# The memory output projection in one piece: PE's order before the feed-forward part

## The chip, the cores and the metric

The kernel runs on all 8 NeuronCores of one Trainium2 chip, as one program on each core and without exchange between them. Each core computes 128 of the 1024 rows of the output: cores 2k and 2k+1 share a block of 256 rows, the even core has its even rows and the odd core its odd rows. Every core reads all weights from memory by itself. The metric is the device time of the slowest core, in microseconds (us). Core 6 is the slowest core of the profiled execution, so the rows below are core 6's unless they say otherwise.

## The reference, cut to what matters

One decoder layer in float32, with a sequence of 1024 rows and a width of 1024. The part that the change touches is the end of the memory attention and the start of the feed-forward part:

```python
h = h + mixed @ w_out[l]
h = h + _memory_attention(_rmsnorm(h, g_mem_q[l]), _rmsnorm(mem, g_mem_kv[l]), w_q_mem[l], w_kv_mem[l], w_o_mem[l])
h = h + _swiglu(_rmsnorm(h, g_ffn[l]), w_ffn_gate[l], w_ffn_up[l], w_ffn_down[l])
return _rmsnorm(h, g_final)
# _memory_attention ends with  o.reshape(B, S, 512) @ w_o;   _swiglu(n) is (silu(n @ w_gate) * (n @ w_up)) @ w_down
```

`w_o` is 512 x 1024, the gate and up matrices are 1024 x 2816, and the down matrix is 2816 x 1024.

## The kernel before, in words

**Three products for one.** A float32 matrix product is made of three products of rounded parts: each operand is split in a part `hi`, rounded to a shorter format, and a part `lo`, the rest. The three are hi times hi, hi times lo and lo times hi. For each unit of weights ACT (ScalarE) writes `hi` from the raw weights (`round_w`, L951; `round_w2`, L956), and DVE (VectorE) then writes `lo` as raw minus `hi` (`rest`, L1198; `rest2`, L1203). PE waits for the first before it starts a unit, and for the second before its third product. An activation is split in the same way after PE has transposed it: `round_turned` on ACT (L1025), then `rest_turned` on DVE (L1243), which also frees the PSUM bank.

**The weights as two streams.** The weights up to the memory output projection come as 72 units of 512 KB. The feed-forward part comes as 33 units of 1 MB (the second stream, `load2`, L521): units 0 and 1 are the first column chunk of the gate matrix, 2 and 3 that of the up matrix, 4 and 5 the second chunk of gate, and so on to unit 21; 22 to 32 are the down matrix. There are nine buffers for them: units 0 and 1 and units 4 and 5 lie in `w2a`, 2 and 3 in `w2b`, 6 to 8 in `w2c`, and unit v reuses the buffer of unit v - 9. All loads are issued by one queue, SP's, in a fixed order, and each waits there for its buffer. Units 6 to 8 wait until the last group of the memory output projection is complete (`group_full` reaches `G_OM[-1] + 1`), since their buffers overlay those of the first stream. Unit v from 9 on waits until PE has used unit v - 9.

**What sets the order.** A list `GROUPS` numbers the steps of PE (a group ends in one PSUM bank; bank = number mod 3 for nearly all). PE, ACT and DVE each loop over the slots s of this list. PE runs group s in slot s; ACT and DVE treat group s - 1 in slot s, and after it they round the weights which the tables `SPLITS` and `SPLITS2` give to that slot. So the list and the table are the order of three engines. `SLOTS_FIRST2` names the slots in which the feed-forward units 0, 1, 2 and 3 are rounded; the later units follow in the order of `AHEAD`.

**Around the change.** After the memory attention, `omt` transposes its output; the groups `om` are the two column halves of the output projection (two units of 512 KB each, L615). DVE's `grow` adds a half to the residual `h` (L1379) and multiplies it by the gain of the next norm into `hg` (L1384). The groups `h2t` transpose the two halves of `hg` (L687) into `u_hi`, `u_lo`, the activations of the feed-forward part. The norm's factor itself comes later, from `square_sum` on ACT, behind which ACT loads the table of the silu function (L1139). `first_chunk` begins the feed-forward part on PE: gate unit 0, the transposes of the second half of `hg`, up unit 2, gate unit 1, up unit 3. In it the products are at L865, and at L908 for the down matrix. PE transposes the hidden chunks (`hidt`, L687) between them.

Of the kernel before, what the change touches and what calls it, by code (L numbers as in the profile page):

```python
# [65 lines left out]
def add_group(name, n_units, again=None):  # L66
    global N_UNITS
    if again is None:
        units = list(range(N_UNITS, N_UNITS + n_units))
        N_UNITS += n_units  # L70
    else:
        units = GROUPS[again][1]
    GROUPS.append((name, units))
    return len(GROUPS) - 1
# [46 lines left out]
G_MV = [add_group("mv", 4)]  # L121
G_QMT = add_group("qmt", 0)
G_MV.append(add_group("mv", 4, G_MV[0]))
G_OMT = [add_group("omt", 0) for _ in range(2)]
G_OM = [add_group("om", 2)]
G_H2T = [add_group("h2t", 0)]
G_OM.append(add_group("om", 2))
G_H2T.append(add_group("h2t", 0))
N_RING1_GROUPS = len(GROUPS)


# [101 lines left out]


LOADS_FIRST2 = (G_MV[0], G_MV[0], EXTRA_LAST_GROUP + 1, EXTRA_LAST_GROUP + 1)
SLOTS_FIRST2 = (G_MV[1], G_OM[0], G_OM[0], G_OM[1])
SPLITS2 = {}
for _v, _s in enumerate(SLOTS_FIRST2):
    SPLITS2.setdefault(_s, []).append(_v)
# [66 lines left out]
def blk(n, size=P):  # L306
    return slice(n * size, (n + 1) * size)
# [9 lines left out]
def build(nc, x_t, x_own, mem_t, positions, gains, gain_rows, weights, weights2, ident_d, rope_d, bias_d, mask_d, out):  # L317
    with ExitStack() as ctx:
# [138 lines left out]
        def mem_bank(c):  # L457

            return ps[:, (7, 3)[c], :]

        T_GROUPS = [G_OBT, G_OAT, *G_MIXT, *G_H1T, *G_OMT, *G_H2T] + [
            G_FF[("hidt", c)] for c in range(len(FF_CHUNKS) - 1)] + [G_LAST_HIDT]

        def turned_to(g):
# [5 lines left out]
            if g in G_OMT:  # L470
                c = G_OMT.index(g)
                return t_hi[:, blk(c, 2), :], t_lo[:, blk(c, 2), :], NM
            for pair, hi, lo in ((G_MIXT, t_hi, t_lo), (G_H1T, u_hi, u_lo), (G_H2T, u_hi, u_lo)):
                if g in pair:
                    c = pair.index(g)
                    return hi[:, blk(c, 4), :], lo[:, blk(c, 4), :], HALF
            c = T_GROUPS.index(g) - T_GROUPS.index(G_H2T[1]) - 1
            n = FF_CHUNKS[c][1] // P
# [5 lines left out]
        def _(sp):  # L484
# [15 lines left out]
            def load2(v):  # L500
# [10 lines left out]
                elif v < SLOTS2:  # L511

                    sp.wait_ge(group_full, G_OM[-1] + 1)
                else:
# [63 lines left out]
        def _(pe):  # L578
# [111 lines left out]
            def wait_turned(g):  # L690

                wait_evacuated(pe, g)
# [76 lines left out]
            def main(g):  # L769
# [56 lines left out]
                elif name == "out":  # L826
                    def split(j, n):
                        if g == G_OUT[0] and n == 0 and j in (0, 2):
                            wait_turned(G_MIXT[j // 2])
                    weight_moves(g, to, view(t_hi, slice(0, P)), view(t_lo, slice(0, P)), before=split)  # L830
                elif name in ("h1t", "h2t"):
                    c = (G_H1T if name == "h1t" else G_H2T).index(g)
                    pe.wait_ge(hg_ready, c + 1 + 2 * (name == "h2t"))
# [10 lines left out]
                elif name == "om":  # L844
                    def split(j, n):
                        if g == G_OM[0] and n == 0:
                            wait_turned(G_OMT[j])
                    weight_moves(g, to, view(t_hi, slice(0, P)), view(t_lo, slice(0, P)), before=split)

            def ffn_unit(kind, c, j):  # L850

                g = G_FF[(kind, c)]
                w = FF_CHUNKS[c][1]
                units = FF_UNITS[(kind, c)]
                v = units[j]
                per_unit = KT // len(units)
                _, w_lo_v, w_hi_v = unit2(v)
                if j == 0:
                    open_bank(g)
                pe.wait_ge(w2_rounded, v + 1)  # L860
                for n, (a, wt) in enumerate(((u_hi, w_hi_v), (u_lo, w_hi_v), (u_hi, w_lo_v))):
                    if n == 2:
                        pe.wait_ge(w2_rest, v + 1)
                    for m in range(per_unit):
                        ins = pe.matmul(bank_of(g)[:, 0:w], a[:, j * per_unit + m, :], wt[:, blk(m, w)],  # L865
                                        start=(j == 0 and n == 0 and m == 0),
                                        stop=(v == units[-1] and n == 2 and m == per_unit - 1))
                ins.then_inc(group_full if v == units[-1] else w2_used, 1)

            def first_chunk():  # L870

                wait_turned(G_H2T[0])
                ffn_unit("gate", 0, 0)
# [63 lines left out]
        def _(act):  # L937
# [132 lines left out]
            def square_sum(n, parts):  # L1070

                for g in parts:
                    wait_evacuated(act, g)
                step(act.activation(square_of[:], h[:], ACT.Square, scale=D ** -0.5, accum_out=norm[:, n, 0:1]))
                inverse_rms(n, eps[:])
# [36 lines left out]
            for s in range(VB_FIRST, N_RING1_GROUPS + 1):  # L1112
# [24 lines left out]
                if g == G_H2T[1]:  # L1137
                    square_sum(1, G_OM)
                    act.preload_act_table(ACT.Silu)  # L1139
# [42 lines left out]
        def _(dve):  # L1182
# [187 lines left out]
            def grow(g, bank, row):  # L1370

                pair = G_OUT if row == 0 else G_OM
                c = pair.index(g)
# [221 lines left out]
```

## Time and profile before

| | |
|---|---|
| runs of the kernel before | 470.85, 472.99 and 478.8 us, median 472.99 us |
| the profiled execution | 470.21 us, of which the span of core 6 is 468.4 us |
| spans of the eight cores | 456.3 to 468.4 us |
| PE, DVE, ACT busy | 433.3, 305.6, 261.8 us (93%, 65%, 56% of the span) |
| chain that ended last | PE 68%, DMA 11%, DVE 11%, ACT 5% |
| moved by DMA | 82.01 MB, 175 GB/s in the mean |

A share of busy time is a mean over the whole span. The page's second part cuts the span into 40 slices: from the 30th slice on the DMA engines are near 90% busy in almost every slice until shortly before the end, while they rest in many slices before. So what a row says of one stage doesn't hold for the next one.

### The profile page before, as it was taken

To read this page: it belongs to the slowest core of one execution; us is meant where nothing else is said; L and a number is where in the kernel's file an instruction comes from. 1 tells how busy PE (TensorE), PEld (TensorE's weight loads), DVE (VectorE), ACT (ScalarE), POOL (GpSimd) and SP (SyncE) were. 2 spreads that over 40 slices of the span, in tenths; PEclk is the share of its full clock that TensorE was granted. 3 is DMA by queue.
4 is the path that set the end of the run, shared out by engine and by line. 5 is a ranking of instruction groups with operands and counts; after the bars stand their busy time and mean duration, and the time that the engine had idled before them with its cause. 6 is when DMAs were issued, how large, how long until landed. Compare 5 with 4: busy or idle time off the path is not lost.

```text
span 468.4 us, 5415 instructions; the slowest of 8 cores (456.3 to 468.4 us)
## 1 busy us (share of the span) xinstructions
PE 433.3 (93%) x2112; PEld 354.6 (76%) x2112; DVE 305.6 (65%) x335; ACT 261.8 (56%) x300; POOL 0.2 (0%) x4
## 2 busy tenths in 40 slices
PE   1999999999999999999999799998895999997994
PEld 0888788778777878897887577787674888877883
DVE  2992335477734544896834966988646599888692
ACT  4952484435553555553635559758455687667661
POOL 0000000000000000000000000000000000000000
PEclk9999999999999999999999799999998999998998
DMA  7960147241100032134317469698938799999931
GB/s 201 314 198 0 43 137 225 85 141 52 45 1 0 1 114 74 46 106 146 127 45 228 141 203 317 181 352 275 327 86 323 243 326 326 344 339 339 350 156 45
DMA packets 18488, 82.01 MB, mean 175 GB/s; under 512 B 2432, under 2 KB 2688, under 8 KB 14112
## 3 DMA queue, kind: packets, MB, share of 16 engines
q1 hardware_dynamic: 18464, 81.68, 53.4%
q8 instruction: 17, 0.28, 0.2%
q14 instruction: 7, 0.06, 0.1%
HBM read 80.68 MB, written 0.52 MB: 173 GB/s over the span
## 4 chain that ended last, share of the span: by engine, by line
PE 68%; DMA 11%; DVE 11%; ACT 5%; issue 3%; DVEq 0%; SPq 0%; ACTq 0%
PE ps L615 19%; PE ps L597 12%; PE ps L865 9%; PE ps L731 7%; DMA w_raw<-weights_in 7%; PE ps L908 7%; PE ps L646 5%; DMA w2a_raw<-weights_in 4%; PE ps L679 4%; DVE w_lo L1198 3%; PE ps L664 2%; ACT w_hi L951 2%; PE ps L687 2%; DVE e L1294 1%; DVE wx_lo L1198 1%
## 5 line engine op out<-in xcount | busy, mean ns | idle before, releaser
L1198 DVE TENSOR_TENSOR w_lo<-w_raw,w_hi 128x1024 fp32r<-128x1024 f32 x61 | 72.8, 1222 | 47.4 <-ACT w_hi L951 47.0
L951 ACT ACTIVATE w_hi<-w_raw 128x1024 fp32r<-128x1024 f32 x61 | 62.1, 1050 | 15.4 <-DMA w_raw<-weights_in 15.4
L1203 DVE TENSOR_TENSOR w2a<-w2a_raw,w2a 128x2048 fp32r<-128x2048 f32 x16 | 36.5, 2289 | 11.5 <-ACT w2a L956 11.5
L615 PE MATMUL ps<-w_hi,n_hi 128*128 128x512 f32 x112 | 36.7, 408 | 0.0
L615 PE MATMUL ps<-w_hi,n_lo 128*128 128x512 f32 x112 | 34.9, 392 | 0.0
L615 PE MATMUL ps<-w_lo,n_hi 128*128 128x512 f32 x112 | 34.8, 391 | 0.0
L956 ACT ACTIVATE w2a<-w2a_raw 128x2048 fp32r<-128x2048 f32 x16 | 30.4, 1916 | 7.5 <-DMA w2a_raw<-weights_in 7.5
L597 PE MATMUL ps<-n_hi,w_hi 128*128 128x512 f32 (+1 forms) x128 | 29.5, 372 | 0.0
L597 PE MATMUL ps<-n_hi,w_lo 128*128 128x512 f32 (+1 forms) x128 | 28.2, 362 | 0.0
L597 PE MATMUL ps<-n_lo,w_hi 128*128 128x512 f32 (+1 forms) x128 | 28.2, 362 | 0.0
L1291 DVE SCALAR_TENSOR_TENSOR e<-z,e 128x1024 f32<-128x1024 f32 x8 | 9.8, 1226 | 24.2 <-ACT e L1040 24.2
L597 PEld LDWEIGHTS ps<-n_lo,w_hi 128*128 128x128 f32 x128 | 23.2, 188 | 2.5
L597 PEld LDWEIGHTS ps<-n_hi,w_lo 128*128 128x128 f32 x128 | 23.2, 188 | 2.5
L615 PEld LDWEIGHTS ps<-w_hi,n_lo 128*128 128x128 f32 x112 | 21.4, 191 | 4.6
L615 PEld LDWEIGHTS ps<-w_lo,n_hi 128*128 128x128 f32 x112 | 21.3, 190 | 4.5
L615 PEld LDWEIGHTS ps<-w_hi,n_hi 128*128 128x128 f32 x112 | 20.7, 193 | 4.7 <-issue 1.2
L597 PEld LDWEIGHTS ps<-n_hi,w_hi 128*128 128x128 f32 x128 | 22.5, 188 | 2.3
L731 PE MATMUL ps<-w_hi,n_hi 128*128 128x512 f32 x48 | 14.5, 424 | 10.5 <-ACT w_hi L951 10.5
L1203 DVE TENSOR_TENSOR w2c_lo<-w2c_raw,w2c_hi 128x2048 fp32r<-128x2048 f32 x9 | 20.4, 2290 | 4.3 <-ACT w2c_hi L956 4.3
L1307 DVE COPY p_t<-ps 128x512 f32<-128x512 f32 (+1 forms) x16 | 9.9, 619 | 19.8 <-PE ps L664 19.8
L865 PE MATMUL ps<-w2a,u_hi 128*128 128x512 f32 x80 | 20.7, 389 | 0.0
L1044 ACT ACTIVATE z<-z 128x1024 f32<-128x1024 f32 x8 | 8.5, 1061 | 20.8 <-DVE z L1295 20.8
(228 smaller groups left out, 856.9 us busy)
## 6 DMA issues: line engine op xcount, KB each, us to landing
w_raw<-weights_in SPq DMA_DIRECT2D x61, 512.0 KB, 6.1
w2a_raw<-weights_in SPq DMA_DIRECT2D x16, 1024.0 KB, 15.0
w2c_raw<-weights_in SPq DMA_DIRECT2D x9, 1024.0 KB, 16.8
w2b_raw<-weights_in SPq DMA_DIRECT2D x8, 1024.0 KB, 16.5
wx_raw<-weights_in SPq DMA_DIRECT2D x11, 512.0 KB, 8.9
x_f<-x_t_in SPq DMA_DIRECT2D x8, 512.0 KB, 12.6
gain_r<-gain_rows_in SPq DMA_DIRECT2D x3, 512.0 KB, 9.1
mem_f<-mem_t_in SPq DMA_DIRECT2D x1, 1024.0 KB, 6.2
```

The costliest lines, as they stand in the source:

```text
L597: ins = pe.matmul(to, w[:, blk(k)], mv(k), start=(n == 0 and k == 0), stop=(n == 2 and k == KT - 1))
L615: ins = pe.matmul(to, a(j * per_unit + m), w[:, blk(m, HALF)], start=(j == 0 and n == 0 and m == 0), stop=(u == units[-1] and n == 2 and m ...
L646: ins = pe.matmul(bank[:, 0:hi - lo], q[rows, t, :], k[rows, t, lo:hi], start=True, stop=True)
L679: ins = pe.matmul(ps[:, 7, 0:HD], p_t[:, i % 2, 4 * c + m, :], v[:, n, blk(hd, HD)], start=(n == 0), stop=(n == blocks - 1))
L731: ins = pe.matmul(bank_of(g), a[:, k, blk(g)], w[:, blk(m, HALF)], start=(k == 0 and n == 0), stop=(last and n == 2))
L865: ins = pe.matmul(bank_of(g)[:, 0:w], a[:, j * per_unit + m, :], wt[:, blk(m, w)], start=(j == 0 and n == 0 and m == 0), stop=(v == units[ ...
L908: ins = pe.matmul(ps[:, 3 + c, :], a[:, 2 * j + m, :], wt[:, m * D + c * HALF:m * D + (c + 1) * HALF], start=(j == 0 and n == 0 and m == 0 ...
L951: act.activation(hi, raw, ACT.Copy).then_inc(w_rounded, 1)
L956: act.activation(hi, raw, ACT.Copy).then_inc(w2_rounded, 1)
L1198: dve.tensor_tensor(lo, raw, hi.bitcast(F32), ALU.subtract).then_inc(w_rest, 1)
L1203: dve.tensor_tensor(lo, raw, hi.bitcast(F32), ALU.subtract).then_inc(w2_rest, 1)
L1307: dve.tensor_copy(p_t[:, i % 2, 4:4 + n, :].rearrange("p n q -> p (n q)"), ps[:, 6, 0:n * P]).then_inc(pt_dve, 1)
```

## The change

PE's order becomes: both halves of the output projection, then the transposes of the first half of `hg`, then `first_chunk` as before. The units 2 and 3 of the feed-forward part, which ACT and DVE rounded in the slots of the first and the second half of the projection (with unit 1 ahead of 2), move behind the transposes of the first and the second half of `hg`. Unit 1 stays in its slot. SP's order of loads is the same.

```diff
-G_OM = [add_group("om", 2)]
-G_H2T = [add_group("h2t", 0)]
-G_OM.append(add_group("om", 2))
-G_H2T.append(add_group("h2t", 0))
+G_OM = [add_group("om", 2) for _ in range(2)]
+G_H2T = [add_group("h2t", 0) for _ in range(2)]
 N_RING1_GROUPS = len(GROUPS)
...
-SLOTS_FIRST2 = (G_MV[1], G_OM[0], G_OM[0], G_OM[1])
+SLOTS_FIRST2 = (G_MV[1], G_OM[0], G_H2T[1], N_RING1_GROUPS)
```

The line numbers of the kernel after are 2 lower. On PE, at the transposes of the first half of `hg` (each row of the projection is two products of one unit, L615), before:

```order
L615 MATMUL ps<-w_hi,t_lo 128x512 x2
L615 MATMUL ps<-w_lo,t_hi 128x512 x2
L687 MATMUL ps<-ident,hg 128x128 x4
L615 MATMUL ps<-w_hi,t_hi 128x512 x2
L615 MATMUL ps<-w_hi,t_lo 128x512 x2
```

and now:

```order
L613 MATMUL ps<-w_hi,t_hi 128x512 x2
L613 MATMUL ps<-w_hi,t_lo 128x512 x2
L613 MATMUL ps<-w_lo,t_hi 128x512 x2
L685 MATMUL ps<-ident,hg 128x128 x4
L863 MATMUL ps<-w2a,u_hi 128x512 x4
L863 MATMUL ps<-w2a,u_lo 128x512 x4
```

The transposes of `hg` stood between the two halves of the projection, six rows of products on either side, and stand behind all twelve now, directly ahead of the first product of gate unit 0.

On DVE, from the rests of the attention's transposed output (`t_lo`) on, before:

```order
L1243 TENSOR_TENSOR t_lo<-ps,t_hi 128x256 x2
L1203 TENSOR_TENSOR w2a<-w2a_raw,w2a 128x2048
L1203 TENSOR_TENSOR w2b<-w2b_raw,w2b 128x2048
L1379 TENSOR_TENSOR h<-h,ps 128x512
L1384 TENSOR_TENSOR hg<-h,gain_r 128x512
L1243 TENSOR_TENSOR u_lo<-ps,u_hi 128x512
L1203 TENSOR_TENSOR w2b<-w2b_raw,w2b 128x2048
L1379 TENSOR_TENSOR h<-h,ps 128x512
L1384 TENSOR_TENSOR hg<-h,gain_r 128x512
L1243 TENSOR_TENSOR u_lo<-ps,u_hi 128x512
```

and now:

```order
L1241 TENSOR_TENSOR t_lo<-ps,t_hi 128x256 x2
L1201 TENSOR_TENSOR w2a<-w2a_raw,w2a 128x2048
L1377 TENSOR_TENSOR h<-h,ps 128x512
L1382 TENSOR_TENSOR hg<-h,gain_r 128x512
L1377 TENSOR_TENSOR h<-h,ps 128x512
L1382 TENSOR_TENSOR hg<-h,gain_r 128x512
L1241 TENSOR_TENSOR u_lo<-ps,u_hi 128x512
L1201 TENSOR_TENSOR w2b<-w2b_raw,w2b 128x2048
L1241 TENSOR_TENSOR u_lo<-ps,u_hi 128x512
L1201 TENSOR_TENSOR w2b<-w2b_raw,w2b 128x2048
```

The rests of units 2 and 3 (`w2b`) stood ahead of the two `grow` steps, and stand each behind a rest of `u_lo` now. On ACT, from the roundings of the attention's output (`t_hi`) on, before:

```order
L1025 ACTIVATE t_hi<-ps 128x256 x2
L956 ACTIVATE w2a<-w2a_raw 128x2048
L956 ACTIVATE w2b<-w2b_raw 128x2048
L1025 ACTIVATE u_hi<-ps 128x512
L956 ACTIVATE w2b<-w2b_raw 128x2048
L1025 ACTIVATE u_hi<-ps 128x512
L1074 ACTIVATE square_of,norm<-h 128x1024
L1078 ACTIVATE norm<-norm,eps 128x1
L1079 ACTIVATE norm<-norm 128x1
L1139 ACT_TABLE_LOAD
L956 ACTIVATE w2a<-w2a_raw 128x2048 x2
```

and now:

```order
L1023 ACTIVATE t_hi<-ps 128x256 x2
L954 ACTIVATE w2a<-w2a_raw 128x2048
L1023 ACTIVATE u_hi<-ps 128x512
L954 ACTIVATE w2b<-w2b_raw 128x2048
L1023 ACTIVATE u_hi<-ps 128x512
L1072 ACTIVATE square_of,norm<-h 128x1024
L1076 ACTIVATE norm<-norm,eps 128x1
L1077 ACTIVATE norm<-norm 128x1
L1137 ACT_TABLE_LOAD
L954 ACTIVATE w2b<-w2b_raw 128x2048
L954 ACTIVATE w2a<-w2a_raw 128x2048 x2
```

The rounding of unit 2 is behind the first `u_hi` now, and that of unit 3 is behind the table load.

## Rows read from the trace of the kernel before

**Rows 1.** Spans and mean granted TensorE clock of two cores of a pair.

```profile
core 6: 468.4 us, clock 0.978
core 7: 459.7 us, clock 0.985
```

**Rows 2.** Chain of work that ended last: start us, us, what ran.

```profile
355.36 2.28 DVE w2b L1203
357.64 0.61 DVE h L1379
...
358.28 0.70 DVE hg L1384
...
406.23 18.53 DMA w2a_raw<-weights_in
...
424.78 1.93 ACT w2a L956
...
429.02 0.61 DVE hid_lo L1243
```

**Rows 3.** Timeline, 350 to 372 us: start us, us, instruction, [idle before, releaser].

```profile
353.57 0.61 PE L615 MATMUL ps<-w_lo,t_hi 128*128 128x512 f32 x2
...
359.02 1.12 PE L687 MATMUL ps<-ident,hg 128*128 128x128 f32 x4 [4.84 <-DVE hg L1384]
...
360.18 0.60 ACT L1025 ACTIVATE u_hi<-ps 128x512 fp32r<-128x512 f32 x1 [5.26 <-PE ps L687]
360.67 1.90 ACT L956 ACTIVATE w2b<-w2b_raw 128x2048 fp32r<-128x2048 f32 x1
...
360.81 0.69 DVE L1243 TENSOR_TENSOR u_lo<-ps,u_hi 128x512 fp32r<-128x512 f32 x1 [1.84 <-ACT u_hi L1025]
...
363.79 1.07 PE L865 MATMUL ps<-w2a,u_hi 128*128 128x512 f32 x4
...
366.51 0.60 PE L687 MATMUL ps<-ident,hg 128*128 128x128 f32 x4
...
367.15 0.60 ACT L1025 ACTIVATE u_hi<-ps 128x512 fp32r<-128x512 f32 x1 [4.58 <-PE ps L687]
...
369.37 1.28 ACT L1139 ACT_TABLE_LOAD   x1
```

**Rows 4.** Timeline of SP's queue: start us, us, loads of the feed-forward units.

```profile
348.06 1.29 SPq L521 DMA_DIRECT2D w2a_raw<-weights_in  x2
363.99 1.28 SPq L521 DMA_DIRECT2D w2c_raw<-weights_in  x3
```

**Rows 5.** Stretches of core 6: us, engines' busy us, clock, DMA share, GB/s.

```profile
356.00:361.60 5.60, 2.58 (x8) 2.24 (x9) 3.63 (x4) 1.43 (x2) 0.00 (x0) 0.76 0.99 412
361.60:365.00 3.40, 3.40 (x15) 2.79 (x14) 2.40 (x2) 0.97 (x1) 0.00 (x0) 0.89 0.04 17
365.00:367.00 2.00, 2.00 (x13) 1.68 (x12) 1.19 (x2) 0.00 (x0) 0.00 (x0) 1.00 0.62 111
...
371.00:424.70 53.70, 53.13 (x256) 44.34 (x255) 46.65 (x27) 39.97 (x27) 0.00 (x0) 1.00 0.99 333
```

**Rows 6.** One stretch of core 7, same columns.

```profile
356.00:360.50 4.50, 4.50 (x18) 3.60 (x18) 3.36 (x4) 1.48 (x1) 0.00 (x0) 0.85 0.09 16
```

**Rows 7.** Timeline of PE on core 4, and its stretch behind that row.

```profile
336.87 1.99 PE L743 MATMUL ps<-km,qm 128*128 128x256 f32 x8 [1.71 <-DVE qm L1314]
...
336.80:341.00 4.20, 4.13 (x18) 3.50 (x19) 1.82 (x6) 1.90 (x7) 0.00 (x0) 1.00 0.56 238
```

**Rows 8.** The same row and stretch of core 6.

```profile
337.53 2.92 PE L743 MATMUL ps<-km,qm 128*128 128x256 f32 x8 [2.06 <-DVE qm L1314]
...
337.50:342.40 4.90, 4.87 (x15) 3.91 (x16) 1.88 (x5) 2.12 (x7) 0.00 (x0) 0.65 0.39 161
```

**Rows 9.** Timeline of core 6: PE's last long wait.

```profile
429.76 0.63 PE L687 MATMUL ps<-ident,hid 128*128 128x128 f32 x4 [2.45 <-DVE hid_lo L1243]
```

## The prediction

> **What bounds the kernel now.** I read the spans of the cores first. Core 6 ends last at 468.4 us; its neighbour core 7 ends at 459.7 [rows 1]. So what counts is the end of a slow core, and I follow core 6.
>
> Next comes the chain of work that ended last, read where the change lies. At 355.36 DVE makes the rest of feed-forward unit 2, for 2.28 us; only then does it add the first half of the projection to h (0.61) and make hg (0.70) [rows 2]. The timeline shows who waits for it: PE's last product of that half starts its pair at 353.57 and is done at 353.57 + 0.61 = 354.2, and PE then stands idle for 4.84 us until hg is there [rows 3]. The second half of the projection, which needs nothing of hg, stands behind the transposes and waits too.
>
> Third, I ask whether a gain there arrives at the end. Later in the same chain stands one long piece of DMA, 18.53 us from 406.23, then ACT's rounding of that unit at 424.78, and the rest of a hidden chunk at 429.02 [rows 2]. The unit that lands at 424.8 is unit 23, the second one of the down matrix: ACT has it ahead of the hidden chunk's rounding, DVE has its rest ahead of the chunk's rest, and PE's next transposes wait for that bank. PE loses 2.45 us there, and from 429.76 it runs without a stall to its end [rows 9]. From 429.76 to the end of the span, 468.4, are 38.6 us which move as one piece. So the end of core 6 hangs on the landing of unit 23, not on PE's progress before it: in 371 to 424.7 the 16 DMA engines are 99% busy at 333 GB/s [rows 5], which is 1.049 MB / 333 = 3.15 us for each 1 MB unit, while PE uses a unit in 366.51 - 363.79 = 2.72 us [rows 3]. The feed-forward part is bound by its loads on this core.
>
> Fourth, then, SP's queue and the DMA stretches. Units 4 and 5 are issued at 348.06; units 6 to 8 wait for the end of the projection and are issued at 363.99 [rows 4]. The engines run out of work before that: 17 GB/s in 361.6 to 365.0, and 111 GB/s in the 2 us after it [rows 5]. This hole in the load stream is what the projection's late end costs.
>
> **The change part by part.** Nothing is added or removed; instructions change places on PE, DVE and ACT, and SP's order stays.
>
> *The projection in one piece.* The second half's 12 products follow at 354.2 and take the 2.72 us of 12 warm products of the same size [rows 3], so the projection ends at 356.9, and units 6 to 8 are issued then: 363.99 - 356.9 = 7.1 us earlier. At 356.9 the engines are still busy with units 4 and 5 (412 GB/s until 361.6) [rows 5], so there is no hole any more. Against a steady 333 GB/s the hole lost 3.4 x (333 - 17) + 2.0 x (333 - 111) = 1520 KB, which are 4.6 us of the stream. That is the gross gain for every later landing.
>
> *What the pair takes back.* In 356 to 361.6 core 6 moves 412 GB/s instead of its usual 333 [rows 5], and that is when core 7 moves nothing (16 GB/s in 356 to 360.5: core 7's own hole) [rows 6]. The change closes core 7's hole too. Core 6 then has 333 instead of 412 for 5.6 us and loses 5.6 x 79 = 442 KB, or 1.3 us. Net: 4.6 - 1.3 = 3.3 us. The Trainium skill, HBM Reference, Specifications, states this rule, and it speaks against the change's full gain: the two cores of a pair share the bandwidth of one memory domain, one alone streams at about 425 GB/s, and with both streaming each gets about 358. The trace agrees on the first figure (412) and has less than the second (333). By the page's share the take-back would be an estimated 5.6 x (412 - 358) / 358 = 0.8 us, and the sum 0.5 us better.
>
> *PE, ACT and DVE on the way to gate unit 0.* On DVE unit 1's rest ends at 355.4, where unit 2's began [rows 2]; h and hg of the first half take 0.61 + 0.70 and are there at 356.7, before PE ends the projection. Those of the second half follow at 356.9 and end at 358.3. PE transposes hg from 356.9 for 0.60 (the warm row at 366.51); ACT's u_hi takes 0.60, to 358.2; DVE's u_lo, behind the second hg, 0.69, to 359.0 [rows 3]. Gate unit 0 starts at 359.1 instead of 363.79, 4.7 us earlier. The idle time of 4.84 shrinks to some 1.6 us while u_hi and u_lo are made.
>
> *The clock behind that wait.* After 1.71 us of idle PE core 4 kept a granted clock of 1.00 [rows 7]; after 2.06 us core 6 had 0.65 [rows 8], and after the 4.84 us it had 0.76 in 356 to 361.6 [rows 5]. A wait of 1.6 us lies nearest to core 4's, so I take none. At worst it costs what it cost before: transposes and second half took 363.79 - 359.02 = 4.77 us against 0.60 + 2.72 warm [rows 3], 1.5 us. Those are PE's, and they are covered by the load stream.
>
> *Units 2 and 3.* Unit 2 is rounded behind the first u_hi, from 358.2 for 1.90, and its rest takes 2.28, to 362.4; PE reaches its third product of that unit at about 364.0, so this costs nothing. Unit 3's rounding moves behind the table load. From the second u_hi to the table load's end are 369.37 + 1.28 - 367.15 = 3.5 us [rows 3]; with u_hi at 362.5 the table is there at 366.0, unit 3's hi at 367.9 and its rest at 370.2. PE wants them at 367.7 and 369.5, and loses some 0.7 us. So PE is about 4.0 us ahead of its old times from there, 2.5 if the clock falls. ACT does the units 4 to 8 without a pause behind that, 4.7 - 1.9 = 2.8 us earlier than before, which is no later than PE or the landings need them.
>
> *What is late next.* PE comes to its last long wait 4.0 us earlier, unit 23 lands 3.3 us earlier, so that wait grows from 2.45 to about 3.2 us, and PE's restart and all behind it move by 3.3 us.
>
> **The sum.** The profiled execution took 470.21 us, 1.8 us more than its span. 470.21 - 3.3 = **467.0 us** (rounded up). This execution is the lower edge of the runs shown: their median, 472.99, is 2.8 us above it. Bounds of the main term: with the ramp of 365 to 367 kept, the hole gives 3.4 x 316 / 333 = 3.2, less 1.3, so 1.9 us; with nothing taken back, 4.6 us. Own range of this case: 465.6 to 468.3.
>
> **The rivals.**
> *A, more than that.* If the clock does fall at gate unit 0, PE comes only 2.5 us earlier, its wait for unit 23's chunk shrinks to 2.45 - 3.3 + 2.5 = 1.7 us, and behind a wait of 1.71 us the clock stayed at 1.00 [rows 7]; PE then runs the first units behind 429.76 warm and saves up to the 1.5 us that a fall costs. With nothing taken back this is 470.21 - 4.6 - 1.5 = 464.1 us. For it: the waits lie close to the edge. Against: it needs two things to fall together.
> *B, next to nothing.* The pair of cores moves the same bytes at one shared rate, and the stretches of 412 GB/s already use most of what the other core leaves. If the take-back is as large as the hole, the end stays: 470 us. Against it: 412 is far from twice 333, so a hole wastes bandwidth of the pair.
> *C, slower.* Both cores of each pair now stream from the same moment on. If their shared rate falls, unit 23 lands later: from 363 on, 18 units must land, 18 x 3.15 = 56.7 us at 333 GB/s. The 3.3 us are gone when the rate falls by 6%, below 314 GB/s; at 305 the same bytes take 61.9 us, 5.2 more, and the time is 470.21 + 1.9 = 472.1 us. Against it: in 371 to 424.7 both already stream, at 333 GB/s [rows 5].
> That the order is not what the words say is no rival: the rows of PE, DVE and ACT above show it.
>
> **How the numbers follow.** My forecast has a chance of 0.60, A 0.15, B 0.17, C 0.08. The predicted time is 467.0 us. Runs of the kernel before spread from 470.21 to 472.99 without the highest, so the changed kernel's median may lie up to 2.8 us above its profiled run; with A's 464.1 below and this above, the range is 463.8 to 470.8, which leaves out some of B, C and the far side of A. A difference of 2%, 9.4 us, is about what a measurement of this kernel can tell from no change. None of the cases reaches it from the profiled run; against the median, 463.5 would, close to A's end. Faster by over 2%: 0.06. Within 2%: 0.90. Slower by over 2%: 0.04, C with a much lower rate.
>
> **What would show it.** In the trace after: PE's wait ahead of the first transposes of hg gone, and one of about 1.6 us ahead of the first gate product; units 6 to 8 issued about 7 us earlier against the projection's first half; no stretch of empty DMA engines on core 6 after unit 2's issue, and about 333 GB/s in 356 to 361.6; gate unit 0 4.7 us earlier relative to that first half; unit 23's landing 3.3 us earlier; PE's last long wait still there and longer by up to 1 us. I am wrong if the hole stays (the load waits for something else), if the landing of unit 23 moves by less than 2 us although the hole is gone (B, C), or if another core with another bound becomes the slowest.

## The result, and the profile after

The changed kernel takes 467.17 us in the median of its runs, the kernel before 472.99 beside it. The measured ratio is 0.9907, with an interval of 0.9885 to 0.9929: of some 470.5 us that is 4.4 us less, 3.3 to 5.4. The prediction's range holds the time, 0.2 us from its 467.0, and the change is within 2%. The profiled execution of after took 467.7 us, that of before 470.21. Times are medians of all executions. The ratios leave out executions in which one half of the chip was slowed against the other by a lower granted TensorE clock, and runs marked 0.81 below had a lower clock in the feed-forward part on half of the cores or more in every execution, like the kernel before beside them, and decide nothing.

The spans of the cores, core by core, show the first difference [rows 1]. Now it is core 7 that ends last, and its neighbour ends 9.9 us earlier:

```profile
core 6: 456.0 us, clock 0.991
core 7: 465.9 us, clock 0.981
```

The timeline of core 7 around the change (start us, us, engine, line, instruction, in brackets the idle time ahead of it and what ended it; lines are two lower than before). It answers to [rows 3]:

```profile
351.72 0.71 PE L613 MATMUL ps<-w_hi,t_hi 128*128 128x512 f32 x2 [0.29 <-DVE t_lo L1241]
...
356.81 0.61 PE L613 MATMUL ps<-w_lo,t_hi 128*128 128x512 f32 x2
...
357.37 0.66 PE L685 MATMUL ps<-ident,hg 128*128 128x128 f32 x4
...
359.53 1.19 PE L863 MATMUL ps<-w2a,u_hi 128*128 128x512 f32 x4 [1.51 <-DVE u_lo L1241]
...
365.24 1.28 ACT L1137 ACT_TABLE_LOAD   x1
...
366.54 1.92 ACT L954 ACTIVATE w2b<-w2b_raw 128x2048 fp32r<-128x2048 f32 x1
...
368.51 1.20 PE L863 MATMUL ps<-w2b,u_hi 128*128 128x512 f32 x4
...
370.84 1.20 PE L863 MATMUL ps<-w2b,u_hi 128*128 128x512 f32 x4 [0.21 <-DVE w2b L1201]
371.64 0.88 PEld L863 LDWEIGHTS ps<-w2a,u_hi 128*128 128x128 f32 x4
371.88 1.08 PE L863 MATMUL ps<-w2a,u_hi 128*128 128x512 f32 x4
```

The projection runs as one piece from 351.72 to 357.4, and the transposes of hg follow with no idle time named ahead of them, where 4.84 us stood. The two cores that ended last stood at slightly different times, so from here on I measure from the projection's first product (351.72 on core 7 of after, 351.2 on core 6 of before). Gate unit 0 starts 359.53 - 351.72 = 7.8 us behind it; before it was 12.6.

The loads, in the timeline of SP's queue on core 7 (same columns), and the stretches of core 7 (us; busy us of PE, PEld, DVE, ACT, POOL; clock; DMA share; GB/s). They answer to [rows 4, 5]:

```profile
357.46 1.52 SPq L519 DMA_DIRECT2D w2c_raw<-weights_in  x3
```

```profile
356.00:361.60 5.60, 4.09 (x20) 3.00 (x19) 4.36 (x6) 2.40 (x2) 0.00 (x0) 1.00 1.01 315
361.60:365.00 3.40, 3.40 (x19) 2.81 (x18) 1.87 (x2) 1.93 (x4) 0.00 (x0) 1.00 1.01 320
365.00:367.00 2.00, 2.00 (x11) 1.65 (x10) 0.00 (x0) 1.95 (x3) 0.00 (x0) 1.00 1.05 348
...
371.00:422.20 51.20, 50.18 (x241) 41.77 (x242) 46.59 (x27) 37.67 (x26) 0.00 (x0) 1.00 1.00 338
```

Units 6 to 8 are issued 5.7 us behind the projection's start, not 12.8. The hole is gone: 320 and 348 GB/s where 17 and 111 stood. The first stretch pays for part of it, with 315 GB/s in place of 412. And the granted clock is 1.00 (2.4 GHz) through all of them, behind the 1.51 us of idle time too.

Where the gain arrives is read in the chain of work that ended last (start us, us, what ran), which answers to [rows 2], and in the timeline of PE on core 7, which answers to [rows 9]:

```profile
402.97 19.24 DMA w2a_raw<-weights_in
422.23 1.92 ACT w2a L954
424.18 2.29 DVE w2a L1201
426.47 0.61 DVE hid_lo L1241
```

```profile
418.67 1.22 PE L863 MATMUL ps<-w2b,u_hi 128*128 128x256 f32 x8 [1.02 <-ACT silu L1157]
...
427.21 0.63 PE L685 MATMUL ps<-ident,hid 128*128 128x128 f32 x4 [2.53 <-DVE hid_lo L1241]
427.60 1.80 PE L906 MATMUL ps<-w2a,hid_hi 128*128 128x512 f32 x4
429.20 1.91 PE L906 MATMUL ps<-w2a,hid_lo 128*128 128x512 f32 x4
```

The chain still ends through the landing of unit 23, the rounding and the rest of a hidden chunk behind it. Measured from the projection's start, that landing stood at 424.78 - 351.2 = 73.6 us and stands at 422.23 - 351.72 = 70.5: 3.1 us earlier. PE still waits there, 2.53 us, and from its restart at 427.21 to the end are 465.9 - 427.21 = 38.7 us (38.6 before). From the projection's start to the end, the slow core of the four pairs took 117.75 us in the mean before and takes 114.6 now: 3.1 less, the same as the landing.

### The profile page after: what moved, and what is told of

Read it like the earlier page. It is cut to its first block, busy times and chain, and to the rows that moved or that the text cites. A ratio compares the mean times of both kernels' runs of the same rounds, so it can differ in the third digit from the quotient of the medians.

```text
span 465.9 us, 5415 instructions; the slowest of 8 cores (456.0 to 465.9 us)
## 1 busy us (share of the span) xinstructions
PE 433.2 (93%) x2112; PEld 353.7 (76%) x2112; DVE 305.2 (66%) x335; ACT 262.1 (56%) x300; POOL 0.2 (0%) x4
## 4 chain that ended last, share of the span: by engine, by line
PE 67%; DMA 12%; DVE 11%; ACT 6%; issue 4%; DVEq 0%; SPq 0%; ACTq 0%
PE ps L613 19%; PE ps L595 12%; PE ps L729 8%; DMA w_raw<-weights_in 7%; PE ps L863 7%; PE ps L906 7%; PE ps L644 5%; DMA w2a_raw<-weights_in 4%; PE ps L677 4%; DVE w_lo L1196 3%; PE ps L662 2%; ACT w_hi L949 2%; PE ps L685 1%; DVE e L1292 1%; DVE wx_lo L1196 1%
## 5 line engine op out<-in xcount | busy, mean ns | idle before, releaser
L1201 DVE TENSOR_TENSOR w2b<-w2b_raw,w2b 128x2048 fp32r<-128x2048 f32 x8 | 18.2, 2288 | 6.5 <-ACT w2b L954 6.4
```

The lines of the kernel that those rows point to most:

```text
L1201: dve.tensor_tensor(lo, raw, hi.bitcast(F32), ALU.subtract).then_inc(w2_rest, 1)
```

## The experiments

Two theories were to be told apart. **L** (loads): the gain comes from closing the hole in the load stream, and arrives through unit 23's landing. **P** (PE): it comes from the idle time of PE that is gone, through gate unit 0 starting earlier.

### PE's order alone

The changed kernel, with the rounding of units 2 and 3 put back where it was:

```diff
-SLOTS_FIRST2 = (G_MV[1], G_OM[0], G_H2T[1], N_RING1_GROUPS)
+SLOTS_FIRST2 = (G_MV[1], G_OM[0], G_OM[0], G_OM[1])
```

> PE's new order alone: both halves of the projection run in one piece, but units 2 and 3 are rounded in the slots of the two halves as before, so DVE still makes the rest of unit 2 (2.28 us) ahead of h and hg, and that of unit 3 between the two halves. Units 6 to 8 are issued about 7 us earlier, as in the change, while gate unit 0 starts only about 0.5 us earlier than before (363.3 instead of 363.8 against the same start of the projection). Theory L (the end hangs on the landing of unit 23, which moves with the hole in the load stream): unit 23 lands 3.3 us earlier, PE's long wait of 2.45 us at the hidden chunk nearly goes, since PE comes only 0.5 us earlier, and with the wait the fall of the clock behind it goes (1.5 us): about 466 us, as good as the whole change or up to 1 us better. Rival P (the gain is PE's idle time of 4.84 us): gate unit 0 is hardly earlier, so about 470 us, no change.

It ran first on a chip at 0.81 in the feed-forward part: 485.68 us beside 486.66. The same kernel was then run again on another chip:

> PE's new order alone, once more, on a chip where the feed-forward part runs at a granted clock near 1.00: on the first chip that part ran at 0.81, a unit took PE longer than its load, and PE was the bound. At full clock theory L (the end hangs on unit 23's landing) has this kernel at 465 to 467 us against some 470.5 before, although gate unit 0 starts hardly earlier. Rival P (PE's idle time is the gain) has it at 470 us, no change.

There it took 467.37 us beside 471.32, ratio 0.9934 (0.9905 to 0.9963). The timeline of core 6, its slowest, and three of its stretches:

```profile
355.83 1.62 SPq L519 DMA_DIRECT2D w2c_raw<-weights_in  x3
...
358.68 0.66 PE L685 MATMUL ps<-ident,hg 128*128 128x128 f32 x4 [2.87 <-DVE hg L1382]
...
362.81 2.08 PE L863 MATMUL ps<-w2a,u_hi 128*128 128x512 f32 x4 [3.47 <-DVE u_lo L1241]
...
427.75 0.60 PE L685 MATMUL ps<-ident,hid 128*128 128x128 f32 x4
428.10 1.17 PE L906 MATMUL ps<-w2a,hid_hi 128*128 128x512 f32 x4
```

```profile
356.00:361.60 5.60, 0.66 (x4) 0.42 (x4) 5.53 (x6) 2.04 (x2) 0.00 (x0) 0.95 0.99 342
361.60:365.00 3.40, 2.19 (x5) 1.83 (x6) 1.15 (x2) 0.00 (x0) 0.00 (x0) 0.50 1.01 323
...
371.00:424.70 53.70, 53.70 (x257) 44.92 (x256) 47.22 (x28) 43.38 (x30) 0.00 (x0) 1.00 0.96 325
```

PE idles even more than before (2.87 + 3.47 us), the clock falls to 0.50 (1.2 GHz) behind it, and gate unit 0 starts 12.0 to 12.7 us behind the projection's start on the eight cores, 12.1 in the mean; in the kernel before it was 12.6 to 13.9, 13.2 in the mean. P leaves this kernel some 1.1 us, yet 3.1 us of the 4.4 are here (1.7 to 4.5 by the interval). The loads are early (5.7 us behind the start) and the engines have 323 GB/s where the hole was: the rest is L's. At unit 23's chunk PE no longer waits, on any core: it comes later than in the changed kernel, and the unit has landed. With the wait, the slow first products behind it are gone too: from 427.75 to the end of this core's span are 464.8 - 427.75 = 37.1 us, where core 6 of before took 38.6. Taken alone, then, PE's order brings the landing, and PE's own progress becomes the bound (it is busy for all of 371 to 424.7). What the later rounding adds is the difference of the two ratios, 1.3 us, which their intervals don't tell from nothing.

### The hole put back

The changed kernel, in which SP issues units 6 to 8 only when PE has used up units 0 and 2, the first two in its order:

```diff
                     sp.wait_ge(group_full, G_OM[-1] + 1)
+                    sp.wait_ge(w2_used, 2)
```

> The whole change, but the loads of units 6 to 8 wait in addition until PE has used the second feed-forward unit (some 14 us behind the projection's start, against 12.8 us before the change). So PE keeps its 4.8 us at gate unit 0, and the hole in the load stream is back, about 1 us longer than before. Theory L: unit 23 lands as late as before or 1 us later, PE waits about 4 us longer for its chunk: 470 to 471.5 us, the gain gone. Rival P: the time of the change, 466 us.

> The whole change with the loads of units 6 to 8 held until PE has used the second feed-forward unit, at full clock. Theory L: the hole in the load stream is back, about 1 us longer than before, and the gain goes: 470 to 471.5 us. Rival P: the time of the change, 466 us. On the first chip, with PE as the bound at 0.81, it was 5.6 us faster than the kernel before, as P has it there.

On the chip of f1 it took 472.0 us beside 471.32, ratio 1.0035 (1.0004 to 1.0066). In its profiled execution cores 2 to 5 had 0.81 in the feed-forward part; core 6 is one of the others. Its queue, PE in the timeline, and its stretches:

```profile
362.85 1.28 SPq L520 DMA_DIRECT2D w2c_raw<-weights_in  x3
```

```profile
356.56 1.19 PE L864 MATMUL ps<-w2a,u_hi 128*128 128x512 f32 x4 [1.50 <-DVE u_lo L1242]
...
429.10 0.63 PE L686 MATMUL ps<-ident,hid 128*128 128x128 f32 x4 [2.48 <-DVE hid_lo L1242]
```

```profile
356.00:361.60 5.60, 5.04 (x24) 4.19 (x25) 3.48 (x3) 3.04 (x4) 0.00 (x0) 1.00 0.73 272
361.60:365.00 3.40, 3.40 (x17) 2.81 (x16) 0.00 (x0) 3.31 (x6) 0.00 (x0) 1.00 0.00 0
365.00:367.00 2.00, 1.96 (x9) 1.30 (x8) 1.49 (x1) 2.00 (x2) 0.00 (x0) 1.00 0.73 283
```

Here PE is as early as in the changed kernel (7.8 us behind the projection's start on that core), with the same 1.50 us of idle time. But the loads are issued 14.1 us behind it, the engines stand at 0 GB/s for 3.4 us, and the whole gain is gone. On the four cores at full clock the stretch from the projection's start to the end is 117.0, 113.4, 117.4 and 117.8 us, as in the kernel before (112.7 to 119.1). The loads are issued up to 1.3 us later than in the kernel before (12.8 to 14.1 us), which is too little to hide a gain of 4.4 us: at full clock the earlier gate unit 0 alone brings no gain.

On the chip at 0.81 the same kernel took 481.05 us beside 486.66. The stretches of core 7 there, and PE in its timeline:

```profile
380.00:400.00 20.00, 20.00 (x80) 16.65 (x79) 16.56 (x11) 12.57 (x8) 0.00 (x0) 0.81 1.00 315
...
420.00:440.00 20.00, 20.00 (x105) 17.81 (x104) 16.65 (x11) 14.60 (x11) 0.00 (x0) 0.81 1.00 345
```

```profile
386.82 1.22 PE L864 MATMUL ps<-w2c_hi,u_hi 128*128 128x512 f32 x4
...
389.98 0.70 PE L686 MATMUL ps<-ident,hid 128*128 128x128 f32 x4
```

PE is busy without a gap in these stretches at a granted clock of 0.81, between its two levels. A unit's twelve products take 389.98 - 386.82 = 3.16 us there, as long as its load of 3.15 us, and not longer than it, as the expectation of f1 has it. PE no longer outruns the loads, so such a run does not tell L from P, and the 5.6 us, seen at this clock alone, stay unexplained.

### The hidden chunk ahead of unit 23

If the wait at unit 23 is what the end hangs on, it can be taken away: ACT and DVE make hidden chunk 3 ahead of units 22 and 23 instead of behind them. On ACT (the same edit with rest2 and rest_turned on DVE):

```diff
+EARLY_HIDT = 4
...
+                if c == EARLY_HIDT:
+                    round_turned(G_FF[("hidt", c - 1)])
                 for v in AHEAD[c][1]:
                     round_w2(v)
-                if c:
+                if c and c != EARLY_HIDT:
                     round_turned(G_FF[("hidt", c - 1)])
```

> The whole change, and hidden chunk 3 is rounded on ACT and DVE ahead of units 22 and 23 instead of behind them. Theory L says that PE's long wait before the down products comes from that place behind unit 23's landing: the wait of 2.5 us goes and with it the fall of the clock behind it, 3 to 4 us in all, as far as the last units land in time: 462 to 463.5 us, and no long wait of PE at the transposes of chunk 4. Rival (the loads bound PE there anyway, and PE then waits for the down units themselves): the wait moves to units 23 to 26, and the time stays at 465.5 to 466.5 us.

> The whole change and hidden chunk 3 ahead of units 22 and 23, at full clock. Theory L: PE's last long wait of 2.5 us goes with the fall of the clock behind it: 462 to 463.5 us. Rival (the loads bound PE there anyway): the wait moves to the down units, 465.5 to 466.5 us. On the first chip no long wait was left at that place, but PE was the bound there.

On the chip at 0.81: 479.92 us beside 486.66. On the chip of f1: 463.95 us beside 471.32, ratio 0.9852 (0.9815 to 0.989). It is the lowest ratio of all, by some 2.6 us (7.0 less 4.4) below that of the change; the two come from two chips, and their intervals overlap by a little. Its fastest and slowest core, and PE on core 5:

```profile
core 2: 454.1 us, clock 0.988
...
core 5: 458.6 us, clock 0.988
```

```profile
420.17 0.60 PE L686 MATMUL ps<-ident,hid 128*128 128x128 f32 x4
420.53 1.17 PE L907 MATMUL ps<-w2a,hid_hi 128*128 128x512 f32 x4
...
450.05 1.21 PE L907 MATMUL ps<-w2a,hid_hi 128*128 128x512 f32 x4 [0.61 <-DVE w2a L1204]
```

The wait is gone and nothing as long takes its place; one of 0.61 us at a late unit of the down matrix is the longest behind it on any core. The cores now end within 4.5 us of each other, and the stretch from the projection's start to the end is 109.1 to 111.1 us on all eight. That is more than the wait of 2.53 us below the 114.6 us of the change's slow cores; part of it is that core 7 there ran its first products behind the wait slowly (1.80 us for four in the rows of PE above, here 1.17).

### The later rounding alone, and the hidden chunk without the change

The kernel before, with the two units rounded later and PE's order left (the edit of the first experiment the other way round), was run three times:

> The later rounding of units 2 and 3 alone, with PE's order of before: half, transposes, half, transposes. PE's wait for the first half of hg falls from 4.84 to about 2.6 us, and behind 2.6 us the clock still falls; the projection ends about 2.3 us earlier than before, and so are units 6 to 8 issued. Theory L: the hole in the load stream gets 2.3 us shorter, less some of what the other core of the pair takes back: about 468.5 us. Rival P: gate unit 0 starts about 2.3 us earlier: about 468 us. Both theories have more here than nothing and less than the whole change; the run says what this part is worth alone, and whether the parts add up.

> The later rounding of units 2 and 3 alone, with PE's order of before, at full clock. On the first chip PE's wait for hg was 2.63 us here instead of 4.84, so the projection ends some 2.2 us earlier and so are units 6 to 8 issued: the hole in the load stream gets about 2.2 us shorter, less a part for the pair. Theory L: 468.5 to 469.5 us against 470.5 before, ratio 0.996 to 0.998, within the measurement's uncertainty of no change. Rival P (gate unit 0 some 2.2 us earlier): 468.3 us. The run tells how much of the change this part makes alone, and not the theories apart.

> The later rounding of units 2 and 3 alone, with PE's order of before, at full clock: units 6 to 8 issued some 2.2 us earlier, gate unit 0 some 2.2 us earlier. Theory L: 468.5 to 469.5 us, ratio 0.996 to 0.998; rival P: 468.3 us. It tells how much of the change this part makes alone.

All three were on chips at 0.81: 482.94 us beside 486.66, 486.54 beside 489.25, and 476.38 beside 478.89 with a ratio of 0.995 (0.9912 to 0.9987). Core 0 of the last, PE ahead of the transposes of hg, and its feed-forward stretch:

```profile
354.53 0.96 PE L687 MATMUL ps<-ident,hg 128*128 128x128 f32 x4 [2.64 <-DVE hg L1384]
```

```profile
371.00:420.00 49.00, 49.00 (x194) 40.86 (x193) 42.82 (x25) 36.78 (x27) 0.00 (x0) 0.81 1.00 333
```

The idle time is 2.64 us instead of 4.84, and PE is never idle in this feed-forward stretch. That the 2.5 us between the last two medians come from those 2.2 us is not shown, and what this edit is worth at full clock was not measured.

Two more asked whether the edit of the hidden chunk adds to the parts:

> PE's order alone together with hidden chunk 3 ahead of units 22 and 23. With the order alone PE comes so late to the transposes of chunk 4 that it doesn't wait there on any core, and it is the bound. Theory L then says that moving the chunk's rounding ahead does nothing: the time of the order alone, 467 us, ratio 0.993 to before. Rival (the place of the chunk's rounding is worth 3 us wherever it is moved): 464 us, as with the whole change.

> The kernel before, with nothing but hidden chunk 3 ahead of units 22 and 23: the hole in the load stream and PE's idle time of 4.84 us stay. Theory L: on the slow cores PE's wait of 2.45 us at unit 23 goes with the fall of the clock behind it (1.5 us), and PE then bounds all cores: about 466.5 us, ratio 0.990 to 0.993, as much as the change itself gains from the other end. So the two gains don't add up: together they had 0.985. Rival (the loads bound the slow cores to their end): the wait moves to a later unit and the time stays at 469.5 to 470.5 us.

> The kernel before, with nothing but hidden chunk 3 ahead of units 22 and 23; the hole in the load stream and PE's idle time of 4.84 us stay. Theory L, at full clock: PE's wait of 2.45 us at unit 23 goes on the slow cores with the fall of the clock behind it, and PE bounds all cores: about 466.5 us, ratio 0.990 to 0.993. Rival (the loads bound the slow cores to their end): the wait moves to a later unit, 469.5 to 470.5 us. Where the feed-forward part runs at 0.81, as on the first chip, PE is the bound from the start, and both have no change.

All three fell on chips at 0.81 too: PE's order with the hidden chunk 490.64 us beside 489.25, the kernel before with the hidden chunk 488.65 beside 489.25, and again 479.26 beside 478.89. At that clock PE has hardly a wait at unit 23's chunk that could be taken away (none in the stretch above), and neither kernel is faster beyond the spread of its runs. They say nothing of full clock: whether the gains of the parts add up there stays open.

## Why the prediction came out as it did

*The bound.* Right, at full clock: the end of a slow core hangs on unit 23's landing. f3 has the earlier gate unit 0 without the gain, f1 has 3.1 us of the gain with a gate unit 0 only some 1.1 us earlier, and f4 shows that the wait at that unit was still worth something.

*The hole and the pair.* Right in mechanism, and close in size. In 361.6 to 367 core 7 now moves 3.4 x 320 + 2.0 x 348 = 1784 KB where core 6 moved 280, which is 1504 KB or 4.5 us at 333 GB/s (forecast 4.6). In 356 to 361.6 it moves 97 GB/s less, 5.6 x 97 / 333 = 1.6 us (forecast 1.3); its neighbour, core 6, moves 322 GB/s in that stretch, where the neighbour before moved 16 for most of it [rows 6]. That the neighbour is the reason is read from these rows, and no run tested it. Net 2.9 by bytes, 3.1 by the landing, 3.3 forecast. The page of the Trainium skill that was weighed, HBM Reference, Specifications, gives 358 GB/s to each of two cores that stream together; the trace of after has 315 to 348 here, so its smaller take-back of 0.8 us is not what was measured.

*PE's way to gate unit 0.* Right: 4.8 us earlier (forecast 4.7), with 1.51 us of idle time (1.6) and a clock of 1.00. Unit 3 takes 371.88 - 368.51 = 3.37 us of PE against 2.72, so it loses 0.65 (0.7), behind 0.2 us of waiting for that unit's rounding.

*The long wait.* This step missed its size: it was to grow from 2.45 to about 3.2 us and is 2.53 on core 7 (1.65 to 3.43 over the eight). The lead went elsewhere, on the way. Of 4.8 us, 0.65 went at unit 3, some 0.35 at units 0 and 1 (2.86 and 2.93 us to what follows them, not 2.72) and 0.2 behind them. Then PE ran into a landing one step earlier: it waited 1.02 us for a silu at 418.67 (0.57 before), which ACT makes behind the rounding of the unit that landed at 416.12. What is left is 4.8 - 1.2 - 0.45 = 3.15 us of lead against a landing 3.1 earlier, so on this core the wait could hardly grow. Over the four slow cores it did, from 2.5 to 3.0 us in the mean. The sum took no notice, since the restart is set by the landing.

*The slowest core.* The prediction followed core 6 and named another core with another bound as a way to be wrong. It is another core, 7, with the same bound: in the profiled execution of after the slow ones of the pairs are 1, 2, 5 and 7, before they were 0, 2, 4 and 6.

*The rest of the gain.* The traces hold 3.1 us, the runs 4.4 (3.3 to 5.4). The profiled execution of after, 467.7, is 1.6 us above the mean of the runs compared, 466.1, while that of before, 470.21, is at its mean of 470.5. So one execution of each shows the low end of the gain. That the runs hold an additional mechanism of about 1 us was neither shown nor excluded. The median's 0.2 us from the forecast is in part luck: the forecast gain of 3.3 us stands at the low edge of the 4.4 measured (3.3 to 5.4), and the forecast time is 0.9 us above the 466.1.

*The rivals.* A needed nothing taken back, and a fall of the clock at gate unit 0 that leaves the long wait short. The pair took back 1.6 us, the clock at gate unit 0 stayed at 1.00, and core 7's clock behind the long wait is as low as core 6's was (last section). B falls with 3.1 us of landing, C with 338 GB/s in 371 to 422.2.

## What to carry to other kernels

An engine's idle time is not yet a gain: set the time that one unit takes on the engine against the time of its load. Where the load is longer, an edit is worth what it closes of the holes in the load stream (here 4.5 us), less what the neighbour core took out of those holes (1.6), as far as the engine itself keeps up (in f1 it no longer did, and became the bound). After such a gain look at the place where the engine still waits for a landing, and ask what of the work behind it needs that landing: here a hidden chunk stood behind a unit it didn't need, and moving it ahead gave some 2.6 us more, by two ratios whose intervals overlap by a little.

## What was not expected of the hardware

The time of the products did not follow the granted clock in proportion. Twelve products of a unit took 2.72 us at 1.00 and 3.16 us at 0.81 (core 7 of e3 above); 2.72 / 0.81 would be 3.36.

Idle time alone did not tell whether the clock falls. Behind the long wait core 7 of after had 0.66 for 5 us, as core 6 of before had; core 1 of after waited longer and its products ran at full speed at once. The stretch of core 7, and the timeline of core 1:

```profile
427.20:432.20 5.00, 4.99 (x17) 4.07 (x18) 4.57 (x3) 2.72 (x3) 0.00 (x0) 0.66 1.00 344
```

```profile
426.24 0.63 PE L685 MATMUL ps<-ident,hid 128*128 128x128 f32 x4 [3.04 <-DVE hid_lo L1241]
426.63 1.17 PE L906 MATMUL ps<-w2a,hid_hi 128*128 128x512 f32 x4
427.63 1.08 PE L906 MATMUL ps<-w2a,hid_lo 128*128 128x512 f32 x4
```

After 2.53 us the same eight products took 1.80 and 1.91 us on core 7, after 3.04 us 1.17 and 1.08 on core 1. So the prediction's way to read the clock, by the nearest idle time in [rows 7, 8], came out right for 1.51 us and would have for core 7's 2.53 (nearest 2.06, which had 0.65), but not for core 1's 3.04.
